# One decoder step on eight cores: two decay sums and three gate transposes moved into the following unit, 96-row gate products, weight splits and pages handed out anew

## The chip, the cores and the metric

The kernel runs as one program on the 8 cores of one Trainium2 chip, four on each die (cores 0 to 3 and 4 to 7). The metric is the device time of the slowest core in microseconds (us), from one launch. Engines are named as in the profile: PE is the matrix engine, PEld its weight loads, DVE the vector engine, ACT the scalar engine, POOL the general engine (GpSimd), SP the engine that issues most transfers.

## The reference

One step of a hybrid decoder layer, in fp32. A prompt of 1024 positions with 16 meta tokens ahead of it, and 8 samples of 4 new tokens each, go through the same layer. Cut to what matters here:

```
h  = rms_norm(x);  z = h @ w_in                       # one projection for everything
dq, dk, dv, dg, gq, gk, gv, gg, ga = split(z)
lg = log_sigmoid(ga @ gla_wa2 + gla_ba) / 16          # ga: 16 wide; lg: 4 heads x 64
# prompt, gated linear attention (4 heads, 64 x 128 state), chunk by chunk
b  = cumsum(lg);  S = exp(b_last) * S + (k * exp(b_last - b)).T @ v
o  = (q * exp(b)) @ S + causal(q * exp(b) . k * exp(-b)) @ v
# prompt, differential attention: softmax(q1 k1) - lam * softmax(q2 k2), bias by distance
# samples: the same attention over 32 cached pages of 128 positions per sample,
#          fetched through page_table (cache_k, cache_v), and over the new tokens
y  = h + concat(norm(o_d) * silu(dg), norm(o_g) * silu(gg)) @ w_out
```

Outputs are y, the new keys and values, and the gated-attention states, for the prompt and the samples.

## The kernel before

Each core computes 128 of the prompt's positions (its "own" tokens) and one sample. It needs keys, values and decays of the positions ahead of its own, so the prompt's tokens lie in SBUF as nine tiles. fp32 factors are split into a high and a low part (`wh`, `wl` for weights, `xh`, `xl` for tokens), and a product is made of the three products hi·hi, lo·hi and hi·lo.

PE's program is written out by hand, in five stages that follow each other; every engine has its own list of steps in the same order, and semaphores tie them.

**Phase A**, `keys_gates(g)` for the tiles g = 0 to 8. A unit is 24 matmuls that give gated keys and the 16 gate inputs of tile g (L774, L777 and L781, four of each per half). In the middle of unit g, between the halves, stands `logits(g-1)`: two matmuls that turn the gate inputs `ga_t` (hi, a row of ones, lo) into logits (L819 against the high part of `wa2`, L820 against its low part). After the unit come `spread_rstd`, `add_u(g-3)` (24 matmuls, L743 to L745), `suffix(g-2)` (the decay sums of tile g-2 behind each position, L833, and with the tiles before, L835; both in one bank) and `turn_ga(g)`, which transposes the gate inputs (L807). ACT takes the exponential of the decay sums (`edec`, L1322), and DVE multiplies the keys with it (`decayed_keys`, L1637; `keys_lo`, L1653). DVE also casts and subtracts the gate inputs (L1612, L1614) and makes the low parts of tokens (`x_lo`, L1605).

**Own phase**, 18 units of the own tokens (L749 and L750, 16 matmuls to a weight half). The weights come in halves of 512 KB. ACT makes their high parts, and DVE (L1587) the low ones, but for three halves that POOL makes, between gathers of cached key pages:

```
POOL_LO = [(w, 1) for w in range(3, 6)]
pool.tensor_tensor(half(1, w, x), raw_half(w, x), half(0, w, x).bitcast(F32), ALU.subtract)
```

From the ninth unit on, pages of keys that POOL has gathered (L714, a ring of 7) are scored, eight recorded matmuls of 32 columns a page (L966). Four pages are a group; group g's scores lie in bank `(3, 4, 3, 4, 3, 5, 6, 7)[g]`. ACT takes them out (`srow`, L1379), PE transposes them (L973), and ACT copies the transposed ones (`es`, L1384), which counts `es_out` up. How many pages stand in which unit is `PAGE_COUNTS`.

**Key phase**, 18 units (`key_unit(n)`, L743 to L745), whose keys DVE normalises (`kn`, L1976) and PE transposes (L1005). The remaining pages are scored after its first units. In the middle of a unit `score_new` scores the new tokens; later follow the maximum over all scores (`MXT`, `MXB`), the exponentials, their sums (L1939 on DVE, `LSB` on PE), the products inside the chunk (`chunk_products`, after the units in `A_AFTER`), whose causal masks DVE applies head by head (L1882 and seven copies L1886), `sample_products` with `sample_masks`, and, from unit 8, the pages of values (`VALUES_AFTER`, L1101).

**Value phase and projections**: values, the prompt's attention and the output projection. The change leaves these alone.

Of the kernel before, what the change touches and what calls it, by code (L numbers as in the profile page):

```python
# [32 lines left out]
NB, TS = 8, 4  # L33
# [23 lines left out]
GSTACK = 32 + 16  # L57
# [63 lines left out]
def hymba_core(nc):  # L121
# [105 lines left out]
    wa2_lo = a1.take("wa2_lo", [17, CB], F32R)  # L227
# [100 lines left out]
    whi_done, wlo_done, wlo_pool = sem("whi_done"), sem("wlo_done"), sem("wlo_pool")  # L328
# [95 lines left out]
    POOL_LO = [(w, 1) for w in range(3, 6)]  # L424

    def wait_lo(eng, g):

        by_pool = sum(1 for w, x in POOL_LO if 2 * w + x <= g)
        eng.wait_ge(wlo_done, g + 1 - by_pool)
        if by_pool:  # L430
            eng.wait_ge(wlo_pool, by_pool)
# [110 lines left out]
    A_AFTER = {6: (0, 1), 8: (2, 3)}  # L542
    OG_AFTER, ST_AFTER, GSS_AFTER = 10, 12, 14

    NEW_IN, MXT_AFTER, MXB_IN, LSB_AFTER = 6, 6, 7, 9
    VALUES_AFTER = {n: range((n - 8) * NPAGES // (NKV - 8), (n - 7) * NPAGES // (NKV - 8)) for n in range(8, NKV)}
# [45 lines left out]
    def _(sp):  # L592
# [38 lines left out]
        load_x(1)  # L631
        sp.dma_start(tab[:], tab_d).then_inc(table_in, 16)
        sp.dma_start(c4, c4_d).then_inc(table_in, 16)
        load_x(2)
        sp.dma_start(wa2b[:], wa2_d).then_inc(gate_in, 16)
# [62 lines left out]
    @block.gpsimd  # L698
    def _(pool):
        pool.wait_ge(gate_in, 16)  # L700
        pool.tensor_copy(wa2_hi[:], wa2b[:]).then_inc(gate_in, 1)
        pool.wait_ge(gate_in, 17)
        pool.tensor_tensor(wa2_lo[:], wa2b[0:17, :], wa2_hi[0:17, :].bitcast(F32), ALU.subtract).then_inc(gate_in, 1)
# [12 lines left out]


        pool.wait_ge(idx_done, 1)
        pool.wait_ge(u_done, NU)
        for p in range(NPAGES):  # L720
            if p % 2 == 0 and 1 <= p // 2 <= len(POOL_LO):
                w, x = POOL_LO[p // 2 - 1]
                pool.wait_ge(whi_done, 2 * w + x + 1)
                pool.tensor_tensor(half(1, w, x), raw_half(w, x), half(0, w, x).bitcast(F32), ALU.subtract)\  # L724
                    .then_inc(wlo_pool, 1)
            if p >= PR:
                pool.wait_ge(score_done, p - PR + 1)
# [12 lines left out]
    def _(pe):  # L740
# [20 lines left out]
        def keys_gates(g):  # L761

            j = FLOW[g]
            r = rows(j)
            if g >= 2:
                pe.wait_ge(zs_done, g - 1)
            out, last = bank[0:r, 4 + g % 2, 0:W0N], KT - 1
            pe.wait_ge(xhi_done, g + 1)
            for x in range(2):
                half_k = range(x * HK, (x + 1) * HK)  # L770
                if g == 0:
                    pe.wait_ge(whi_done, x + 1)
# [36 lines left out]
        def logits(g, suffixes):  # L809
# [7 lines left out]
            if suffixes >= 1:  # L817
                pe.wait_ge(ed_done, suffixes)
            pe.matmul(bank[0:r, 7, 0:CB], ga_t[:, g % 2, 0:r], wa2_hi[:], start=True, stop=False)  # L819
            pe.matmul(bank[0:r, 7, 0:CB], ga_t[0:17, g % 2, 0:r], wa2_lo[:], start=False, stop=True).then_inc(logit_done, 1)  # L820

        def suffix(j):
# [5 lines left out]
            if j >= 1:  # L828
                pe.wait_ge(lgsum_done, j - 1)
                pe.wait_ge(ed_done, j)  # L830
            after = cc[:, CC["suf"]] if j < NT - 1 else cx[:, CX["sufx"]]
            every = ones[:] if j < NT - 1 else cc[:, CC["onesx"]]
            ins = pe.matmul(bank[0:r, 7, CB:2 * CB], after[0:r, 0:r], lg_of(j)[0:r, :], start=True, stop=(j == 0))  # L833
            if j >= 1:
                ins = pe.matmul(bank[0:r, 7, CB:2 * CB], every[:, 0:r], lgsum[:], start=False, stop=True)  # L835
# [44 lines left out]
        for g in range(NT):  # L880
# [134 lines left out]

        def key_unit(n):
# [7 lines left out]
            for k in range(KT):  # L1024
# [13 lines left out]
        def sample_products():  # L1038

            pe.wait_ge(factor_done, 1)  # L1040
            pe.wait_ge(es_out, NG)
            for hh in range(H):
                g = slice(DK * (hh % 2), DK * (hh % 2) + DK)
                ins = pe.matmul(bank[0:TS, 5 + hh % 2, hh // 2 * TS:(hh // 2 + 1) * TS], fs[g, 1, hh // 2, :],
                                fs[g, 0, hh // 2, :], start=True, stop=True)
            ins.then_inc(a_done, 1)
# [58 lines left out]
        for n in range(NKV):  # L1105
# [7 lines left out]
            if n == 5:  # L1113
                sample_products()
# [151 lines left out]
    def _(act):  # L1266
# [50 lines left out]
        def suffix_decay(j):  # L1317
# [4 lines left out]
            act.activation(edec[0:r, :], bank[0:r, 7, CB:2 * CB], ACT.Exp, scale=1.0 / 16).then_inc(ed_done, 1)  # L1322
# [251 lines left out]
    def _(dve):  # L1574
# [32 lines left out]
        def ga_copy(g):  # L1607
# [6 lines left out]
            dve.tensor_tensor(ga_t[32:GSTACK, g % 2, 0:r], bank[0:16, 6, 0:r], ga_t[0:16, g % 2, 0:r].bitcast(F32),  # L1614
# [627 lines left out]
```

## Time and profile before

| | us |
|---|---|
| times of three runs (slowest core) | 332.72, 334.2, 357.5 |
| median | 334.2 |
| the profiled execution | 334.21 |
| its span on core 5, the slowest | 332.1 |
| spans of cores 0 to 7 | 322.5, 325.9, 323.8, 320.3, 328.0, 332.1, 326.9, 329.4 |
| busy on core 5: PE, DVE, ACT, POOL | 309.0, 192.2, 157.4, 86.5 |

The span is the time from the first to the last recorded instruction of a core; 2.1 us of the time lie around it. On core 5 phase A lasts to about 88, the own phase to 143, the key phase to 237, the value phase to 290 us.

### The profile page before, as it was taken

To read this page: it belongs to the slowest core of one execution; us is meant where nothing else is said; L and a number is where in the kernel's file an instruction comes from. 1 tells how busy PE (TensorE), PEld (TensorE's weight loads), DVE (VectorE), ACT (ScalarE), POOL (GpSimd) and SP (SyncE) were. 2 spreads that over 40 slices of the span, in tenths; PEclk is the share of its full clock that TensorE was granted. 3 is DMA by queue.
4 is the path that set the end of the run, shared out by engine and by line. 5 is a ranking of instruction groups with operands and counts; after the bars stand their busy time and mean duration, and the time that the engine had idled before them with its cause. 6 is when DMAs were issued, how large, how long until landed. Compare 5 with 4: busy or idle time off the path is not lost.

```text
span 332.1 us, 6749 instructions; the slowest of 8 cores (320.3 to 332.1 us)
## 1 busy us (share of the span) xinstructions
PE 309.0 (93%) x2681; PEld 272.9 (82%) x2681; DVE 192.2 (58%) x422; ACT 157.4 (47%) x334; POOL 86.5 (26%) x82
## 2 busy tenths in 40 slices
PE   8897999999988899997889999999998999999996
PEld 8676899897877789985679789787776888999996
DVE  3578899875687776654437752152547435452464
ACT  2777766734486355552433343224542434446330
POOL 0220022120259754656510363563000000000000
PEclk9999999999999799999999998999999999999999
DMA  7987979121458999965560353667000001442202
GB/s 205 266 287 173 200 245 227 37 67 57 120 178 253 278 306 311 318 207 182 154 225 0 90 147 104 187 153 291 2 2 5 2 0 62 162 128 63 67 0 67
DMA packets 17731, 48.40 MB, mean 146 GB/s; under 512 B 3176, under 2 KB 6592, under 8 KB 17700
## 3 DMA queue, kind: packets, MB, share of 16 engines
q1 hardware_dynamic: 12580, 31.18, 32.4%
q0 software_dynamic: 5120, 16.78, 16.6%
q8 instruction: 22, 0.36, 0.5%
q14 instruction: 9, 0.07, 0.1%
HBM read 46.54 MB, written 2.20 MB: 147 GB/s over the span
## 4 chain that ended last, share of the span: by engine, by line
PE 58%; DVE 18%; ACT 9%; issue 4%; POOL 4%; another core or an unknown queue 3%; DMA 3%; SPq 0%; DVEq 0%; ACTq 0%
PE bank L743 8%; PE bank L745 7%; PE bank L744 7%; PE bank L749 6%; PE bank L750 6%; PE bank L1207 3%; DMA xraw<-x 3%; PE bank L774 2%; POOL wl L724 2%; PE bank L1167 2%; PE bank L781 2%; PE bank L777 2%; POOL page L714 2%; ACT e L1508 2%
## 5 line engine op out<-in xcount | busy, mean ns | idle before, releaser
L743 PE MATMUL bank<-wh,xt_s 128*128 128x256 f32 x256 | 76.2, 298 | 0.0
L745 PE MATMUL bank<-wl,xt_s 128*128 128x256 f32 x256 | 72.9, 285 | 0.6 <-issue 0.6
L744 PE MATMUL bank<-wh,xt_s 128*128 128x256 f32 x256 | 72.8, 284 | 0.0
L743 PEld LDWEIGHTS bank<-wh,xt_s 128*128 128x128 f32 x256 | 49.0, 192 | 4.3 <-issue 3.6
L745 PEld LDWEIGHTS bank<-wl,xt_s 128*128 128x128 f32 x256 | 49.2, 192 | 0.8 <-issue 0.8
L744 PEld LDWEIGHTS bank<-wh,xt_s 128*128 128x128 f32 x256 | 49.2, 192 | 0.0
L1587 DVE TENSOR_TENSOR wl<-raw,wh 128x1024 fp32r<-128x1024 f32 (+1 forms) x27 | 34.1, 1266 | 19.2 <-ACT wh L1279 13.6
L714 POOL DMA_INDIRECT page<-kpool,idx x32 | 34.9, 1091 | 34.7 <-PE bank L856 14.7
L749 PE MATMUL bank<-xt_s,wh 128*128 128x264 f32 x144 | 38.9, 304 | 4.2 <-POOL wl L724 3.9
L714 POOL DMA_INDIRECT page<-vpool,idx x32 | 31.7, 989 | 41.2 <-PE bank L1101 32.4
L750 PE MATMUL bank<-xt_s,wl 128*128 128x264 f32 x144 | 36.8, 290 | 0.0
L1279 ACT ACTIVATE wh<-raw 128x1024 fp32r<-128x1024 f32 (+1 forms) x30 | 31.4, 1053 | 7.8 <-DMA raw<-w 6.1
L749 PEld LDWEIGHTS bank<-xt_s,wh 128*128 128x128 f32 x144 | 28.0, 194 | 7.1 <-issue 4.8
L750 PEld LDWEIGHTS bank<-xt_s,wl 128*128 128x128 f32 x144 | 28.0, 195 | 0.1
L1470 ACT ACTIVATE ksq<-bank 128x256 f32<-128x256 f32 (+1 forms) x18 | 6.9, 381 | 41.0 <-PE bank L745 27.6
L1970 DVE TENSOR_REDUCE kst<-ksq 128x4 f32<-128x256 f32 (+1 forms) x18 | 7.5, 418 | 30.4 <-ACT ksq L1470 29.9
L711 POOL CAST xnh<-xraw 128x1024 fp32r<-128x1024 f32 (+1 forms) x8 | 10.2, 1270 | 49.8 <-PE bank L745 44.8
L1548 ACT ACTIVATE vt<-bank,rs 128x256 f32<-128x256 f32 (+1 forms) x18 | 8.5, 472 | 29.5 <-PE bank L745 27.8
L743 PE MATMUL bank<-kh,xnh 128*128 128x256 f32 x56 | 16.1, 287 | 0.0
L1976 DVE TENSOR_TENSOR kn<-bank,kst 128x256 f32<-128x256 f32 (+1 forms) x18 | 7.6, 423 | 14.2 <-ACT kst L1476 8.7
L744 PE MATMUL bank<-kh,xnl 128*128 128x256 f32 x56 | 15.7, 281 | 0.0
L745 PE MATMUL bank<-kl,xnh 128*128 128x256 f32 x56 | 15.7, 280 | 0.0
(346 smaller groups left out, 671.2 us busy)
## 6 DMA issues: line engine op xcount, KB each, us to landing
raw<-w SPq DMA_DIRECT2D x34, 512.0 KB
xraw<-x SPq DMA_DIRECT2D x8, 512.0 KB, 10.2
xr<-xf SPq DMA_DIRECT2D x6, 512.0 KB, 11.2
raw<-w SPq DMA_DIRECT2D x2, 544.0 KB
skew_d<-band_d SPq DMA_DIRECT2D x4, 192.0 KB
xres<-xt SPq DMA_DIRECT2D x1, 528.0 KB, 3.5
yt<-ys SPq DMA_DIRECT2D x4, 132.0 KB
bias<-skew_d SPq DMA_DIRECT2D x2, 256.0 KB, 4.9
```

Of the source, the lines that this page charges most:

```text
L711: pool.tensor_copy(xnh[0:r, n % 3, :], xraw[0:r, visit(j) % NX, :]).then_inc(xn_hi, 1)
L714: pool.indirect_dma_start(page[:, n % PR, :], None, pool_d, bass.IndirectOffsetOnAxis(ap=idx[:, p:p + 1], axis=0)).then_inc(page_in[n % PR ...
L743: pe.matmul(out, ah, bh, start=start, stop=False)
L744: pe.matmul(out, al, bh, start=False, stop=False)
L745: return pe.matmul(out, ah, bl, start=False, stop=stop)
L749: pe.matmul(out, weights(0, w)[:, k, c], moving, start=start, stop=False)
L750: return pe.matmul(out, weights(1, w)[:, k, c], moving, start=False, stop=stop)
L1207: ins = pe.matmul(head_out(h), vt[0:r, i, h * DV:(h + 1) * DV], pt[0:r, PT_SLOT[h], x, :], start=(x == 0), stop=(x == NT - 1))
L1279: act.activation(half(0, w, x), raw_half(w, x), ACT.Copy).then_inc(whi_done, 1)
L1548: act.activation(vt[0:r, i, b * CB:(b + 1) * CB], v_bank(n)[0:r, :], ACT.Copy, scale=rs[0:r, KV_R, i:i + 1])\
L1587: dve.tensor_tensor(half(1, w, x), raw_half(w, x), half(0, w, x).bitcast(F32), ALU.subtract)\
L1976: dve.tensor_tensor(g4(kn[0:r, n % 3, :]), g4(bank[0:r, n % 2, 0:CB]), kst[0:r, n % 2, 2, :].unsqueeze(2).to_broadcast([r, 4, DK]), ALU.mu ...
```

## The change

1. `ga_t` and both parts of `wa2` get 96 rows (before 48, and 17 for the low part), filled with zeros where there was nothing; both gate matmuls contract all 96. The transfer of `wa2b` is 96 KB instead of 48, and is issued ahead of two tables.
2. `turn_ga` of tiles 1 to 3 stands inside the next unit, after its first four matmuls. The decay sums of tiles 0 and 1 stand in the middle of units 3 and 4, in banks 0 and 1; those of tile 1 are made with one matmul instead of two (nothing comes from the tiles before). `logits` waits for an exponential only from the third sum on. DVE's `decayed_keys` and `keys_lo` of these two tiles stand later in its list.
3. The three low parts that POOL made are made by DVE, like all others. POOL's gathers follow each other.
4. Pages of keys: 14 in the own units (before 18) and 18 in the key units, three after each of the first six. Three groups, not four, are complete in the own phase.
5. The chunk products of heads 0 and 1 stand after key unit 7 (before 6); `score_new` in unit 7 (6), the two steps of the maximum one unit later, the sums after unit 10 (9); `sample_products` moves from after unit 5 into the middle of unit 7, behind `score_new`; pages of values begin after unit 9 (8), so that 9 units hold the 32.

```diff
-GSTACK = 32 + 16
+GSTACK = 96
...
-    wa2_lo = a1.take("wa2_lo", [17, CB], F32R)
+    wa2_lo = a1.take("wa2_lo", [GSTACK, CB], F32R)
...
-    POOL_LO = [(w, 1) for w in range(3, 6)]
...
+    EARLY = 2
+
+    def decay_sums(j):
+
+        return bank[0:rows(j), j, 0:CB] if j < EARLY else bank[0:rows(j), 7, CB:2 * CB]
...
-    PAGE_COUNTS = (2, 2, 2, 2, 2, 1, 1, 2, 2, 2), (4, 4, 3, 3)
+    PAGE_COUNTS = (1, 1, 1, 1, 1, 1, 2, 2, 2, 2), (3, 3, 3, 3, 3, 3)
...
-    A_AFTER = {6: (0, 1), 8: (2, 3)}
+    A_AFTER = {7: (0, 1), 8: (2, 3)}
...
-    NEW_IN, MXT_AFTER, MXB_IN, LSB_AFTER = 6, 6, 7, 9
-    VALUES_AFTER = {n: range((n - 8) * NPAGES // (NKV - 8), (n - 7) * NPAGES // (NKV - 8)) for n in range(8, NKV)}
+    NEW_IN, MXT_AFTER, MXB_IN, LSB_AFTER = 7, 7, 8, 10
+    VALUES_AFTER = {n: range((n - 9) * NPAGES // (NKV - 9), (n - 8) * NPAGES // (NKV - 9)) for n in range(9, NKV)}
...
         for p in range(NPAGES):
-            if p % 2 == 0 and 1 <= p // 2 <= len(POOL_LO):
-                w, x = POOL_LO[p // 2 - 1]
-                pool.wait_ge(whi_done, 2 * w + x + 1)
-                pool.tensor_tensor(half(1, w, x), raw_half(w, x), half(0, w, x).bitcast(F32), ALU.subtract)\
-                    .then_inc(wlo_pool, 1)
             if p >= PR:
                 pool.wait_ge(score_done, p - PR + 1)
             gather(kpool, p, p)
...
+                if x == 0 and 2 <= g <= EARLY + 2:
+                    turn_ga(g - 1)
...
+                if x == 0 and 3 <= g <= EARLY + 2:
+                    suffix(g - 3)
                 if x == 0 and g >= 1:
                     logits(g - 1, g - 2)
...
-            if suffixes >= 1:
+            if suffixes > EARLY:
                 pe.wait_ge(ed_done, suffixes)
             pe.matmul(bank[0:r, 7, 0:CB], ga_t[:, g % 2, 0:r], wa2_hi[:], start=True, stop=False)
-            pe.matmul(bank[0:r, 7, 0:CB], ga_t[0:17, g % 2, 0:r], wa2_lo[:], start=False, stop=True).then_inc(logit_done, 1)
+            pe.matmul(bank[0:r, 7, 0:CB], ga_t[:, g % 2, 0:r], wa2_lo[:], start=False, stop=True).then_inc(logit_done, 1)
...
-            if g >= 2:
+            if g >= EARLY + 2:
                 suffix(g - 2)
             if g == 0:
                 turn_x(2)
-            turn_ga(g)
+            if g == 0 or g > EARLY + 1:
+                turn_ga(g)
...
             ga_copy(g - 1)
-            if g >= 3:
+            if g > EARLY + 2:
                 decayed_keys(g - 3)
-            if g >= 4:
                 keys_lo(g - 3)
             if g + 1 < NT:
                 x_lo(g + 1)
+            if g == EARLY + 2:
+                decayed_keys(g - 3)
+                keys_lo(g - 3)
             if g + 2 < NT:
                 weigh(g + 2)
+            if g == EARLY + 1:
+                decayed_keys(g - 3)
             log_decay(g - 1)
```

In the rows below, `lg_own` and `lg_ring` are the log decays of a tile, `wa_hi` and `wa_lo` the parts of `wa2`. First PE's list around unit 3 of phase A, where the first decay sums are made. Before:

```order
L833 MATMUL bank<-lg_own,cc_s 128x256 [waits const_in,lg_done]
L807 MATMUL bank<-cc_s,zs_ring 16x128 [waits ga_out,zs_done]
L774 MATMUL bank<-wh,xt_s 128x272 [waits xhi_done,zs_done]
L774 MATMUL bank<-wh,xt_s 128x272 x3
L777 MATMUL bank<-wh,xt_s 128x272 [waits xlo_done]
L777 MATMUL bank<-wh,xt_s 128x272 x3
L781 MATMUL bank<-wl,xt_s 128x272 x4
L819 MATMUL bank<-wa_hi,ga_t 128x256 [waits ed_done,lg_done,ga_out]
L820 MATMUL bank<-wa_lo,ga_t 128x256
```

After the change, the same place:

```order
L769 MATMUL bank<-wh,xt_s 128x272 [waits xhi_done,zs_done]
L769 MATMUL bank<-wh,xt_s 128x272 x3
L806 MATMUL bank<-cc_s,zs_ring 16x128 [waits ga_out,zs_done]
L774 MATMUL bank<-wh,xt_s 128x272 [waits xlo_done]
L774 MATMUL bank<-wh,xt_s 128x272 x3
L778 MATMUL bank<-wl,xt_s 128x272 x4
L835 MATMUL bank<-lg_own,cc_s 128x256 [waits xw_done,const_in,lg_done]
L818 MATMUL bank<-wa_hi,ga_t 128x256 [waits lg_done,ga_out]
L819 MATMUL bank<-wa_lo,ga_t 128x256
```

The transpose has moved behind the unit's first four matmuls and the decay sum behind its first twelve, and the gate matmul no longer waits for an exponential.

Next PE's list after key unit 0, where L973 is the transpose of a group's scores, `page_in` the arrival of a gathered page and `gvn_out` a result that leaves a bank free. Before:

```order
L973 MATMUL bank<-cc_s,srow 128x128 [waits srow_done]
L966 MATMUL bank<-page,qd 32x128 [waits page_in4]
L966 MATMUL bank<-page,qd 32x128 x3
L966 MATMUL bank<-page,qd 32x128 [waits page_in5]
L966 MATMUL bank<-page,qd 32x128 x3
L966 MATMUL bank<-page,qd 32x128 [waits gvn_out,page_in6]
L966 MATMUL bank<-page,qd 32x128 x3
L966 MATMUL bank<-page,qd 32x128 [waits page_in0]
L966 MATMUL bank<-page,qd 32x128 x3
L743 MATMUL bank<-wh,xt_s 128x256 [waits wlo_pool,s_out,wlo_done,whi_done]
```

After the change:

```order
L976 MATMUL bank<-cc_s,srow 128x128 [waits srow_done]
L969 MATMUL bank<-page,qd 32x128 [waits page_in0]
L969 MATMUL bank<-page,qd 32x128 x3
L969 MATMUL bank<-page,qd 32x128 [waits page_in1]
L969 MATMUL bank<-page,qd 32x128 x3
L969 MATMUL bank<-page,qd 32x128 [waits es_out,page_in2]
L969 MATMUL bank<-page,qd 32x128 x3
L738 MATMUL bank<-wh,xt_s 128x256 [waits s_out,wlo_done,whi_done]
```

Four pages have become three, and the third of them, page 16, is the first of group 4, whose bank 3 is that of group 2: it waits for `es_out`.

Last POOL's list from the start of the own phase. Before:

```order
L714 DMA page<-kpool,idx 128x512 [waits u_done,idx_done]
L714 DMA page<-kpool,idx 128x512
L724 TENSOR_TENSOR wl<-raw,wh 128x1024 [waits whi_done]
L714 DMA page<-kpool,idx 128x512 x2
L724 TENSOR_TENSOR wl<-raw,wh 128x1024 [waits whi_done]
L714 DMA page<-kpool,idx 128x512 x2
L724 TENSOR_TENSOR wl<-raw,wh 128x1024 [waits whi_done]
L714 DMA page<-kpool,idx 128x512
L714 DMA page<-kpool,idx 128x512 [waits score_done] x2
L731 MEMSET ff 128x1536
```

After the change:

```order
L714 DMA page<-kpool,idx 128x512 [waits u_done,idx_done]
L714 DMA page<-kpool,idx 128x512 x6
L714 DMA page<-kpool,idx 128x512 [waits score_done] x2
L726 MEMSET ff 128x1536
L714 DMA page<-kpool,idx 128x512 [waits score_done] x23
```

The three subtractions are gone from the list, and seven gathers follow each other with nothing between them.

## Rows read from the trace of the kernel before

**Rows 1.** Median span and granted clock of each die

```profile
die 0 (median of its cores): 323.1 us, clock 0.993
die 1 (median of its cores): 328.7 us, clock 0.992
```

**Rows 2.** Waits of PE: us in total, times, longest us

```profile
PE bank L749 <- POOL wl L724: 3.9, 3, 1.8
...
PE bank L1005 <- DVE kn L1976: 1.9, 3, 1.1
...
PE bank L833 <- DVE lg_own L1623: 1.1, 1, 1.1
...
PE bank L819 <- DVE ga_t L1614: 0.8, 1, 0.8
PE bank L1101 <- DMA page<-vpool,idx: 0.8, 1, 0.8
```

**Rows 3.** Chain that ended last, phase A: start us, us, what

```profile
58.98 0.20 DVE ga_t L1612
...
59.53 0.38 PE bank L819
...
67.25 0.31 PE bank L819
67.56 0.31 PE bank L820
67.87 0.70 PE bank L774 x4
68.57 0.50 PE bank L777 x4
```

**Rows 4.** Timeline of PE, end of phase A: start, us, instruction, idle before

```profile
86.99 1.22 PE L856 MATMUL bank<-kh,xnh 84*128 84x256 f32 x8 [0.51 <-DVE kh L1649]
```

**Rows 5.** Timeline of DVE in phase A

```profile
28.93 0.43 DVE L1637 TENSOR_TENSOR kr_own<-zs_own,edec 128x256 f32<-128x256 f32 x1 [0.82 <-ACT edec L1322]
...
34.78 0.42 DVE L1637 TENSOR_TENSOR kr_ring<-zs_ring,edec 128x256 f32<-128x256 f32 x1 [0.79 <-ACT edec L1322]
35.78 0.49 DVE L1653 SCALAR_TENSOR_TENSOR kl<-kr_ring,rs,kh 128x256 fp32r<-128x256 f32 x1 [0.58 <-ACT kh L1332]
...
41.94 0.27 DVE L1612 CAST ga_t<-bank 16x128 fp32r<-16x128 f32 x1
```

**Rows 6.** Timelines of POOL and DVE in the own phase

```profile
90.50 0.95 POOL L714 DMA_INDIRECT page<-kpool,idx  x1 [0.27 <-issue]
...
106.51 2.37 POOL L724 TENSOR_TENSOR wl<-raw,wh 128x1024 fp32r<-128x1024 f32 x1
...
92.65 1.22 DVE L1587 TENSOR_TENSOR wl<-raw,wh 128x1024 fp32r<-128x1024 f32 x1
```

**Rows 7.** One line's instructions, L1847 on DVE: durations ns min/median/max, first and last start us

```profile
L1847 DVE COPY qd<-qt x2: 171/1504/2836, 106.1 to 108.9; 64x16 f32<-64x16 f32 x2
```

**Rows 8.** One slice of the own phase: engines busy, granted clock, DMA share, GB/s

```profile
111.00:112.00 1.00, 1.00 (x8) 0.95 (x5) 0.51 (x2) 0.74 (x2) 0.98 (x1) 0.50 1.02 266
```

**Rows 9.** Timelines of PE and ACT around the end of key unit 0

```profile
145.47 1.08 PE L966 MATMUL bank<-page,qd 128*32 128x128 f32 x32
...
149.42 0.25 ACT L1384 ACTIVATE es<-bank 128x128 f32<-128x128 f32 x1
```

**Rows 10.** Timeline of DVE, key units 6 to 9

```profile
178.09 1.25 DVE L1886 COPY atl<-bank 64x64 f32<-64x64 f32 x7
...
179.70 1.25 DVE L1886 COPY atl<-bank 64x64 f32<-64x64 f32 x7
...
186.74 2.07 DVE L1939 TENSOR_REDUCE dstat<-es 128x32 f32<-128x1056 f32 x1
```

**Rows 11.** Timeline of ACT, key unit 1

```profile
152.25 0.38 ACT L1470 ACTIVATE ksq<-bank 128x256 f32<-128x256 f32 x1 [2.41 <-remote]
```

**Rows 12.** Timeline of SP's queue, start of the own phase

```profile
88.66 10.22 SPq L617 DMA_DIRECT2D raw<-w  x4
```

More of the change, by code:

```diff
@@ L327, in hymba_core @@
     xhi_done, xlo_done, xn_hi, xn_done = sem("xhi_done"), sem("xlo_done"), sem("xn_hi"), sem("xn_done")
-    whi_done, wlo_done, wlo_pool = sem("whi_done"), sem("wlo_done"), sem("wlo_pool")
+    whi_done, wlo_done = sem("whi_done"), sem("wlo_done")
     zg_done, zs_done = sem("zg_done"), sem("zs_done")
@@ L422, in raw_half @@
         return raw[:, at:at + HK * width(w)]
-    POOL_LO = [(w, 1) for w in range(3, 6)]
     def wait_lo(eng, g):
[L428 to L431, printed above, removed]
+        eng.wait_ge(wlo_done, g + 1)
     def wait_split(pe, w, x=1):
@@ L631, in _ @@
         load_x(1)
+        sp.dma_start(wa2b[:], wa2_d).then_inc(gate_in, 16)
         sp.dma_start(tab[:], tab_d).then_inc(table_in, 16)
@@ L634, in _ @@
         load_x(2)
-        sp.dma_start(wa2b[:], wa2_d).then_inc(gate_in, 16)
         load_xf(3)
@@ L702, in _ @@
         pool.wait_ge(gate_in, 17)
-        pool.tensor_tensor(wa2_lo[:], wa2b[0:17, :], wa2_hi[0:17, :].bitcast(F32), ALU.subtract).then_inc(gate_in, 1)
+        pool.tensor_tensor(wa2_lo[:], wa2b[:], wa2_hi[:].bitcast(F32), ALU.subtract).then_inc(gate_in, 1)
         for n in range(NU):
@@ L827, in suffix @@
                 pe.wait_ge(const_in, 16 * 3)
-            if j >= 1:
+            if j < EARLY:
+                pe.wait_ge(xw_done, TURNED)
+            elif j >= EARLY + 1:
+                pe.wait_ge(ed_done, j)
+            if j >= 2:
                 pe.wait_ge(lgsum_done, j - 1)
-                pe.wait_ge(ed_done, j)
             after = cc[:, CC["suf"]] if j < NT - 1 else cx[:, CX["sufx"]]
             every = ones[:] if j < NT - 1 else cc[:, CC["onesx"]]
-            ins = pe.matmul(bank[0:r, 7, CB:2 * CB], after[0:r, 0:r], lg_of(j)[0:r, :], start=True, stop=(j == 0))
-            if j >= 1:
-                ins = pe.matmul(bank[0:r, 7, CB:2 * CB], every[:, 0:r], lgsum[:], start=False, stop=True)
+            ins = pe.matmul(decay_sums(j), after[0:r, 0:r], lg_of(j)[0:r, :], start=True, stop=(j <= 1))
+            if j >= 2:
+                ins = pe.matmul(decay_sums(j), every[:, 0:r], lgsum[:], start=False, stop=True)
             ins.then_inc(d_done, 1)
@@ L1014, in score_new, with sample_products @@
             ins.then_inc(new_done, 1)
+        def sample_products():
+            pe.wait_ge(factor_done, 1)
+            pe.wait_ge(es_out, NG)
+            for hh in range(H):
+                g = slice(DK * (hh % 2), DK * (hh % 2) + DK)
+                ins = pe.matmul(bank[0:TS, 5 + hh % 2, hh // 2 * TS:(hh // 2 + 1) * TS], fs[g, 1, hh // 2, :],
+                                fs[g, 0, hh // 2, :], start=True, stop=True)
+            ins.then_inc(a_done, 1)
         def key_unit(n):
@@ L1031, in key_unit @@
                     score_new()
+                    sample_products()
                 if k == HK - 1 and n == MXB_IN:
@@ L1036, in key_unit @@
             ins.then_inc(k_done, 1)
[L1038 to L1046, printed above, removed]
         def chunk_products(heads):
@@ L1112, in _ @@
                 score_page(p)
-            if n == 5:
-                sample_products()
             if n in A_AFTER:
@@ L1321, in suffix_decay @@
                 act.wait_ge(kr_done, j)
-            act.activation(edec[0:r, :], bank[0:r, 7, CB:2 * CB], ACT.Exp, scale=1.0 / 16).then_inc(ed_done, 1)
+            act.activation(edec[0:r, :], decay_sums(j), ACT.Exp, scale=1.0 / 16).then_inc(ed_done, 1)
         def keys_hi(j):
@@ L1583, in split_lo @@
         def split_lo(w, x):
-            if (w, x) in POOL_LO:
-                return
             dve.wait_ge(whi_done, 2 * w + x + 1)
@@ L1613, in ga_copy @@
             dve.wait_ge(ga_out, 2 * g + 1)
-            dve.tensor_tensor(ga_t[32:GSTACK, g % 2, 0:r], bank[0:16, 6, 0:r], ga_t[0:16, g % 2, 0:r].bitcast(F32),
+            dve.tensor_tensor(ga_t[32:48, g % 2, 0:r], bank[0:16, 6, 0:r], ga_t[0:16, g % 2, 0:r].bitcast(F32),
                               ALU.subtract).then_inc(ga_out, 1)
@@ L1957, in _ @@
             b, i, r, t = kv_at(n)
-            if n == 6:
+            if n == NEW_IN:
                 sample_masks()
@@ L2219 @@
               "wa2b": arr(np.concatenate([arr(gla_wa2)[0], arr(gla_ba).reshape(1, CB), np.zeros((15, CB), np.float32),
-                                          arr(gla_wa2)[0]]))}
+                                          arr(gla_wa2)[0], np.zeros((48, CB), np.float32)]))}
     maps = []
```

## The prediction

> **What bounds the kernel now.** I began with the cores: the median span of die 1 is 5.6 us above that of die 0, so the slowest core, which is the time, stands on die 1 [rows 1]. PE is busy for 309.0 of 332.1 us on that core, and every stage is a list of matmuls in a fixed order, so a change is worth what it takes out of PE's time or out of its waits, and little else. The second view is that of PE's waits. The reader is to see that the largest sum is three waits of the own units for the low parts that POOL makes (3.9), and that no other reaches 2: 1.9 for normalised keys, 1.1 and 0.8 in phase A, 0.8 for a page of values [rows 2]. The third view is the chain that ended last, for the places where PE is busy but slow: around the gate matmuls [rows 3]. The fourth is the timeline of the engines that PE waits for. In phase A that is DVE: it takes the gate inputs of successive tiles at 41.94 and, two units later, at 58.98, 8.5 us a unit, while PE, where it sets the pace, needs 7.7 (59.53 to 67.25) [rows 3, 5]. So until 59.5 a shorter PE list gains nothing unless DVE is earlier too, and behind it PE counts.
>
> **1. Gate products over 96 rows.** Each of the two products with 48 and 17 rows takes 0.31, and the four matmuls behind them 0.70 where the next four of the same size take 0.50 [rows 3]. An ordinary matmul of this size comes every 0.125 (0.50 by four). So a pair costs 0.62 + 0.20 where it would cost 0.25, and 0.57 is at stake. Are 96 rows free of it? The nearest row is a matmul over 84 rows: eight of them take 1.22 with the last one's latency, some 0.13 each [rows 4]. I take 96 rows at the full gain, 0.6 a pair; the other end is no gain. Of the nine pairs two stand behind 59.53 where nothing else than PE sets the pace: −1.2.
>
> The Trainium skill, in "TensorEngine Tiling (Array Packing)", section Overview, says that a contraction of at most 64 rows can be packed, for up to twice the speed, which speaks against padding; its Key Properties say that a change of tiling mode drains the engine. The rows above agree with the second, since the price stands at the changes and two products of 48 and 17 rows are not fast; by the first alone the padding would cost a little instead of giving 0.6 a pair.
>
> **2. The early order.** DVE waited for ACT's exponential at 28.93 (0.82) and 34.78 (0.79), and for the high keys at 35.78 (0.58), 2.19 in all [rows 5]. Now `decayed_keys` of tiles 0 and 1 stands behind `x_lo` and `weigh`, and the sums come in the middle of a unit, so the exponential is there when DVE comes to it. DVE, which sets the pace until 59.5, starts its unit-4 work about 2.0 earlier (I keep 0.2 for the longer list ahead). Can PE follow? It waits 1.1 and 0.8 for DVE before 59.5 [rows 2] and saves 0.57 on each of three pairs: 3.6, more than 2.0. So −2.0 at 59.5, and phase A ends −3.2. Ends: −1.2 (DVE no earlier: the exponential only changes who waits for it) and −3.9 (2.19 and three more pairs). The added wait on `xw_done` covers something long done. SP's earlier 96 KB of `wa2b` delays two tables by a fraction of a microsecond; nothing reads them before the bias work.
>
> **3. The three low parts on DVE.** POOL takes 2.37 for one, DVE 1.22 [rows 6]; DVE is busy 58% of the span. With POOL's gone, the 3.9 of waits goes too [rows 2], but DVE gets 3 × 1.22 more in three units; laid into its list, one half is 0.3 late. −3.9 + 0.3 makes about −3.5 (−3.9 to −2.5, if each is 0.45 late).
>
> One small copy on DVE took 2.836 and its twin 0.171, beginning at 106.1 while POOL's subtraction ran from 106.51 to 108.88 [rows 6, 7]: DVE stood still for the POOL operation. The Trainium skill ("SBUF — State Buffer", section SBUF: two separate sides) calls the port pair that both share an exclusive lock held for a whole instruction; by it the gain could be larger, or gathers could block DVE's new subtractions. The sum takes neither.
>
> **4. Clock.** In the microsecond 111 to 112 the granted clock is 0.50, the lower of the two levels, right after the longest of POOL's waits (1.8) [rows 2, 8]. From 110 to 114 the four slices lose some 1.7 us. It should go with the wait: −1.7. But the new wait of step 6 is longer and can cost the same, which I give even odds: +0.9. Net −0.8 (−1.7 to 0).
>
> **5. Pages.** Four pages took 1.08 [rows 9]. They leave the own units and come back in the key units, in two more bunches than before; a change of shape costs 0.2 as in step 1 [rows 3], two edges each, less where the transfer hides: +0.4 (0 to 0.8).
>
> **6. Page 16.** This is the edit that I think costs most. Page 16, third behind key unit 0, is the first of group 4 in bank 3, and waits until ACT has copied group 2's turned scores out of it. Before, groups 0 to 3 were complete in the own phase, group 2's copy lay long back, and ACT did only group 3's at that place. Now that copy is group 2's, and ACT's list has it behind the whole key-norm work of unit 0, at 149.42, done at 149.67, while PE begins the pages at 145.47 and reaches the third 0.54 later, at 146.01 [rows 9]. Nothing between depends on PE, so it doesn't come earlier relative to PE. PE stands for 3.66; next to it, one of the three waits for normalised keys (1.9 in all, 0.6 on average, [rows 2]) is absorbed. **+3.1**, on every core (+2 to +3.7). Behind it on PE is key unit 1.
>
> **7. Decode chain.** The masks of a head cost DVE 1.61 (178.09 to 179.70), a pair 3.2. Heads 2 and 3 now stand in the DVE list right behind heads 0 and 1 and ahead of the row sums (186.74, 2.07) [rows 10], so products of heads 2 and 3 and the sums' matmul both come upon a DVE that is late. Nothing to the full pair: 0 to +3.2. I take half, +1.6, as laying the list out at these durations leaves waits of about 0.9 and 1.25, from which waits of about 0.6 that stand there before go.
>
> **8. Value pages.** 32 in 9 units, not 10: 3.6 a unit instead of 3.2. POOL issues one every 1.22 (0.95 + 0.27, [rows 6]), and PE waited once for a page, 0.8 [rows 2]. One more such wait: +0.8 (0 to +1.6).
>
> **9. Die 1.** Its cores lose time between key units 0 and 9 to transfers: ACT waits for something outside the core, 2.41, at 152.25 [rows 11]. Three pages a unit instead of four may thin that out, or more pages in the key phase may thicken it. Of the 5.6 between the dies [rows 1] I take a quarter as won, −1.5 (−3.5 to +1.1). This is the softest term.
>
> **The sum.** −3.2 − 3.5 − 0.8 + 0.4 + 3.1 + 1.6 + 0.8 − 1.5 = −3.1. The profiled execution took 334.21 (span 332.1 and 2.1 around it), the median of the runs is 334.2, so both give **331.1 us**. A measurement here tells apart about 2%, 6.7 us; by that this is no change.
>
> **Rivals.** *A clean win.* Page 16's wait is absent or covered (ACT's copy falls earlier than I read it), and half of step 7 too: 331.1 − 3.1 − 0.8 = 327.2, and with die 1's stalls gone (2 more) 325.2. For it: PE's waits are the only slack, and steps 1 to 3 remove the largest. Against: the order of both lists is plain. I put the case at 327.
>
> *Slower than before, by the burst of gathers.* POOL issued two gathers and then stood in a subtraction; now seven go out every 1.22, 8.5 us in all, 1.8 MB. At 88.66 SP queues weight halves, four in 10.22 [rows 12]. The slice with the transfers full moved 266 GB/s [rows 8], so the five gathers that come early (1.3 MB) take 4.9 us of it. ACT needs the next half at about 97.6, 9 us behind its issue. If it lands later than that, every microsecond is PE's: up to +5, 336.2. For it: full transfers at 111 already. Against: the stretch around 90 to 100 is not as full, and the same bytes are saved later.
>
> *The pages in the key phase* thicken die 1's stalls (the +1.1 end of step 9, not −1.5): 333.7.
>
> *The change doesn't do what it says in phase A*: DVE stays as late as before, −1.2 instead of −3.2: 333.1.
>
> **Chances.** The forecast 0.42, the clean win 0.2 (a third of it below 327.5 by more than a little), the burst 0.13, the pages 0.13, phase A 0.12. The range that holds 8 in 10 goes from just above the clean win's far end, 325.5, to a little above the burst's 336.2, 337, since several terms have ends of +1 or more above the value taken. Faster by over 2% means under 327.5: most of the clean win's half, and a tail of the forecast where step 6 is small, 0.18. Slower by over 2% means above 340.9, the burst together with a clock drop: 0.04. Within 2%: 0.78.
>
> **What would show it.** In the changed profile: no wait for `wl` from POOL, and L749 waiting for DVE at most 0.3; the gate pair at 0.12 each with no slow matmul behind; DVE's waits for `edec` at units 2 and 3 gone; phase A ending near 85. In the key phase one wait of L969 for `es` of 3 to 4 us behind key unit 0, on every core; small waits of the products and of the sums' matmul for DVE. A wait for raw weights near 95 would speak for the burst. Were the wait of L969 missing, I read ACT's list wrongly, and the time is near 327; were phase A not shorter, steps 1 and 2 failed.

## The result, and the profile after

The median of 20 runs is 338.14 us, against 334.16 us of 20 runs of the kernel before. The ratio is 1.0122 (95% interval 1.0097 to 1.0147): slower, by 4 us, where 3 us faster was forecast. Some executions of either kernel are in a slower state, in which the cores of one die show a clearly lower clock; the medians here count them, the ratios, intervals and clock losses leave them out. The profiled execution took 337.48, its slowest core is now core 4.

Spans and mean granted clock of the changed kernel, to be read against [rows 1]:

```profile
core 4: 335.3 us, clock 0.984
...
die 0 (median of its cores): 328.9 us, clock 0.986
die 1 (median of its cores): 333.4 us, clock 0.987
```

Die 0 is later by 5.8 us and die 1 by 4.7, and the clock is lower on both, 0.986 and 0.987 where it was 0.993 and 0.992. So the loss isn't die 1's trouble, and part of it is clock. Where it arises is read from landmarks: the same instruction on the same core in both traces, the median difference of a die's four cores, in us (minus is earlier).

| start of | die 0 | die 1 |
|---|---|---|
| own unit 0 (right behind phase A's unit 8, ahead of its last sums) | −3.0 | −3.2 |
| own unit 10 | −8.0 | −6.2 |
| ACT's square of key unit 0 | −6.3 | −5.2 |
| the same of key unit 1 | −1.3 | −2.5 |
| key unit 11 | +2.8 | +2.3 |
| key unit 17 | +6.0 | +5.3 |
| end | +5.9 | +5.2 |

The reader is to see that the changed kernel is 5 to 6 us ahead when the key phase begins, and loses 10 to 12 in the key phase alone, in three places: between key units 0 and 1, on the way to unit 11, and behind it. PE's waits on core 4 name them (us in total, times, longest; the answer to [rows 2]):

```profile
PE bank L969 <- ACT es L1386: 3.7, 1, 3.7
PE bank L818 <- DVE ga_t L1614: 3.4, 4, 1.3
PE bank L744 <- DVE wl L1587: 2.6, 5, 0.7
PE bank L1105 <- DMA page<-vpool,idx: 2.4, 3, 1.9
PE bank L1015 <- ACT es L1386: 2.4, 1, 2.4
...
PE bank L1126 <- DVE dstat L1943: 1.0, 1, 1.0
...
PE bank L1058 <- DVE atl L1890: 0.8, 1, 0.8
```

**Page 16.** The timelines of PE and ACT behind key unit 0 (start, us, instruction, idle before), the answer to [rows 9]:

```profile
139.48 0.64 PE L969 MATMUL bank<-page,qd 128*32 128x128 f32 x16
143.83 0.65 PE L969 MATMUL bank<-page,qd 128*32 128x128 f32 x8 [3.71 <-ACT es L1386]
...
143.44 0.25 ACT L1386 ACTIVATE es<-bank 128x128 f32<-128x128 f32 x1
```

PE scores two pages and then stands 3.71 us, until ACT has copied the transposed scores of group 2. The slices of a microsecond around it show what comes next (engines busy, PEclk, DMA share, GB/s; the answer to [rows 8]):

```profile
142.00:143.00 1.00, 0.00 (x0) 0.00 (x0) 0.41 (x1) 0.52 (x2) 0.53 (x1) 1.00 0.74 217
143.00:144.00 1.00, 0.17 (x4) 0.20 (x8) 0.41 (x1) 0.81 (x4) 0.00 (x0) 0.92 0.51 131
144.00:145.00 1.00, 1.00 (x10) 0.62 (x6) 0.41 (x1) 0.00 (x0) 0.22 (x1) 0.50 0.41 164
145.00:146.00 1.00, 1.00 (x6) 1.00 (x6) 0.00 (x0) 0.00 (x0) 0.72 (x1) 0.50 0.08 21
146.00:147.00 1.00, 1.00 (x7) 1.00 (x6) 0.00 (x0) 0.00 (x0) 0.00 (x0) 0.50 0.43 82
```

PE was idle through 142 and starts again at 143.83; from there the granted clock is the lower level (0.50, called half clock below) in three slices and part of two more, 3.4 us. The matmuls of key unit 1 start 0.21 us apart at it, and 0.12 apart when it is over. So a stretch of 3.4 us costs some 1.7. PE waits 3.7 on all eight cores, and all eight go to half clock, from a moment between 141.9 and 145.0; on core 1 it lasts twice as long. In the kernel before no core had it there.

**The second bank wait.** `score_new`, in the middle of key unit 7, waits until all eight groups are copied. The last page now stands behind unit 5, the scores of its group are transposed behind unit 6 (L976, 171.01 on core 4), and ACT copies them at the end of its list for unit 6:

```profile
175.06 0.34 PE L1015 MATMUL bank<-qd,kt 128*4 128x8 f32 x8 [2.37 <-ACT es L1386]
...
172.80 0.38 ACT L1472 ACTIVATE ksq<-bank 128x256 f32<-128x256 f32 x1 [2.41 <-remote]
...
174.66 0.27 ACT L1386 ACTIVATE es<-bank 128x128 f32<-128x128 f32 x1
```

The copy is late twice over: it ends ACT's list, and that list begins late, after a wait for something outside the core (the kind of [rows 11]). On die 0, where ACT has no such wait at this place, `score_new` waits 0.5 to 0.6; on die 1 2.3 to 2.5. In the kernel before, where ACT stands like this too, PE waited for the normalised keys instead: L1005 1.9 to 2.4 for `kn` on the cores of die 1, and 1.0 on die 0. In the changed kernel these waits are 0 to 0.4. So the 2.4 is a new place more than a new loss: the landmarks of die 1 move only from −0.6 to 0.0 between ACT's squares of units 6 and 8.

**Phase A.** The gate pair and what stands behind it, timeline of PE, the answer to [rows 3]:

```profile
64.48 0.28 PE L818 MATMUL bank<-wa_hi,ga_t 96*128 96x256 f32 x1
64.60 0.28 PE L819 MATMUL bank<-wa_lo,ga_t 96*128 96x256 f32 x1
64.72 0.67 PE L769 MATMUL bank<-wh,xt_s 128*128 128x272 f32 x4
65.23 0.66 PE L774 MATMUL bank<-wh,xt_s 128*128 128x272 f32 x4
```

The two products start 0.12 apart and the four matmuls behind take 0.51, not 0.70: the whole 0.57 a pair is gained. The timeline of DVE, the answer to [rows 5]:

```profile
29.97 0.42 DVE L1637 TENSOR_TENSOR kr_own<-zs_own,edec 128x256 f32<-128x256 f32 x1
...
33.93 0.42 DVE L1637 TENSOR_TENSOR kr_ring<-zs_ring,edec 128x256 f32<-128x256 f32 x1
34.92 0.48 DVE L1653 SCALAR_TENSOR_TENSOR kl<-kr_ring,rs,kh 128x256 fp32r<-128x256 f32 x1 [0.58 <-ACT kh L1334]
```

The two waits for `edec` (0.82 and 0.79) are gone, the 0.58 for the high keys is not. PE waits more often for the gate inputs (3.4 in four waits, before 0.8 in one): DVE sets the pace now in more units.

### The profile page after: what moved, and what is told of

It is laid out like the page before. It is cut to its first block, busy times and chain, and to the rows that moved or that the text cites. A ratio compares the mean times of both kernels' runs of the same rounds, so it can differ in the third digit from the quotient of the medians.

```text
span 335.3 us, 6667 instructions; the slowest of 8 cores (326.9 to 335.3 us)
## 1 busy us (share of the span) xinstructions
PE 307.9 (92%) x2679; PEld 273.8 (82%) x2679; DVE 191.0 (57%) x425; ACT 156.8 (47%) x334; POOL 82.9 (25%) x79
## 4 chain that ended last, share of the span: by engine, by line
PE 55%; DVE 23%; ACT 8%; DMA 7%; issue 5%; POOL 1%; another core or an unknown queue 1%; SPq 0%; DVEq 0%; ACTq 0%
PE bank L738 9%; PE bank L740 9%; PE bank L739 8%; PE bank L744 4%; DVE wl L1587 4%; PE bank L745 4%; DMA page<-vpool,idx 3%; PE bank L1209 3%; DMA xraw<-x 3%; PE bank L1169 2%; DMA raw<-w 2%; PE bank L969 2%; PE bank L1105 2%; ACT e L1510 1%; PE bank L1183 1%
## 5 line engine op out<-in xcount | busy, mean ns | idle before, releaser
L738 PE MATMUL bank<-wh,xt_s 128*128 128x256 f32 x256 | 77.6, 303 | 0.0
L740 PE MATMUL bank<-wl,xt_s 128*128 128x256 f32 x256 | 74.1, 289 | 0.0
L739 PE MATMUL bank<-wh,xt_s 128*128 128x256 f32 x256 | 74.0, 289 | 0.0
L738 PEld LDWEIGHTS bank<-wh,xt_s 128*128 128x128 f32 x256 | 50.5, 197 | 5.1 <-issue 4.3
L739 PEld LDWEIGHTS bank<-wh,xt_s 128*128 128x128 f32 x256 | 50.5, 197 | 0.0
L740 PEld LDWEIGHTS bank<-wl,xt_s 128*128 128x128 f32 x256 | 50.4, 197 | 0.0
L714 POOL DMA_INDIRECT page<-kpool,idx x32 | 36.7, 1146 | 51.8 <-PE bank L969 32.4
L1587 DVE TENSOR_TENSOR wl<-raw,wh 128x1024 fp32r<-128x1024 f32 (+1 forms) x30 | 36.8, 1228 | 21.4 <-ACT wh L1281 15.5
L744 PE MATMUL bank<-xt_s,wh 128*128 128x264 f32 x144 | 37.9, 298 | 3.0 <-DVE wl L1587 2.6
L745 PE MATMUL bank<-xt_s,wl 128*128 128x264 f32 x144 | 35.9, 284 | 0.0
L711 POOL CAST xnh<-xraw 128x1024 fp32r<-128x1024 f32 (+1 forms) x8 | 11.8, 1469 | 46.6 <-PE bank L740 39.9
L969 PE MATMUL bank<-page,qd 128*32 128x128 f32 x256 | 11.4, 284 | 5.2 <-ACT es L1386 3.7
```

The costliest lines, as they stand in the source:

```text
L714: pool.indirect_dma_start(page[:, n % PR, :], None, pool_d, bass.IndirectOffsetOnAxis(ap=idx[:, p:p + 1], axis=0)).then_inc(page_in[n % PR ...
L738: pe.matmul(out, ah, bh, start=start, stop=False)
L739: pe.matmul(out, al, bh, start=False, stop=False)
L740: return pe.matmul(out, ah, bl, start=False, stop=stop)
L744: pe.matmul(out, weights(0, w)[:, k, c], moving, start=start, stop=False)
L745: return pe.matmul(out, weights(1, w)[:, k, c], moving, start=False, stop=stop)
```

## The experiments

The ratio is to the kernel before on the same chip, with its 95% interval. "Lost to the clock" is the mean of (1 − mean clock) × span over all cores of the executions that the ratio counts; the kernel before has 1.9 to 2.0 by it on every chip.

| run | us | ratio | lost to the clock, us |
|---|---|---|---|
| the changed kernel | 338.1 | 1.0122 (1.0097 to 1.0147) | 4.7 |
| bank | 332.8 | 0.9977 (0.9941 to 1.0012) | 2.4 |
| act_first | 334.1 | 1.0011 (0.9984 to 1.0037) | 2.5 |
| both_cures | 332.5 | 0.9932 (0.9895 to 0.9970) | 1.6 |
| pages_old | 330.0 | 0.9897 (0.9851 to 0.9943) | 1.9 |
| values_old | 334.7 | 0.9965 (0.9925 to 1.0006) | 3.7 |
| key_phase_only | 342.4 | 1.0264 (1.0204 to 1.0324) | 6.2 |
| early | 332.0 | 0.9930 (0.9895 to 0.9966) | 2.1 |
| pad | 332.7 | 0.9963 (0.9931 to 0.9996) | 2.2 |
| splits | 330.7 | 0.9920 (0.9877 to 0.9962) | 1.0 |
| early_and_splits | 328.6 | 0.9860 (0.9818 to 0.9903) | 1.0 |
| wait_alone | 334.1 | 0.9970 (0.9931 to 1.0010) | 4.1 |

These runs stood on three chips, on which the kernel before took 333.8, 333.8 and 335.2 us, so runs of different chips are compared by their ratios. Theory A and B are those of the expectation that stands ahead of each result.

**Cures for the waits.** One line changes the bank of page 16's group:

```diff
-        return (3, 4, 3, 4, 3, 5, 6, 7)[g]
+        return (3, 4, 3, 4, 5, 3, 6, 7)[g]
```

> The changed kernel with one line more: groups 4 and 5 exchange their banks (3, 4, 3, 4, 5, 3, 6, 7), so page 16 needs only gvn_out, which lies long back. Theory A (the wait for the shared bank is the largest part of the loss, and each wait of this length is followed by 3.4 us at half clock): the 3.7 us wait of the first page of group 4 is gone, and with it the slow clock at 142 to 145 us on every core; 338.1 - 3.7 - 1.7 = 332.7, if nothing takes their place. Theory B (the key phase is slow because 18 pages instead of 14 load the transfers there): the wait moves to the page's arrival or to the next units, and the time stays within 1 us of 338.

Measured 332.8, 1.4% or 4.9 us below the changed kernel by the ratios: theory A. That is the whole of what the change had lost: by its interval, 0.9977 can't be told from the kernel before. On core 1, the slowest, the wait of L969 is gone and the clock is whole where it was 0.50:

```profile
PE bank L818 <- DVE ga_t L1614: 3.7, 4, 1.3
PE bank L744 <- DVE wl L1587: 2.6, 5, 0.7
PE bank L1015 <- ACT es L1386: 2.5, 1, 2.5
```
```profile
143.00:144.00 1.00, 0.33 (x4) 0.20 (x2) 0.64 (x2) 0.61 (x3) 0.48 (x1) 1.00 0.69 217
144.00:145.00 1.00, 1.00 (x27) 0.74 (x25) 0.27 (x2) 0.39 (x1) 0.00 (x0) 1.00 0.72 127
145.00:146.00 1.00, 1.00 (x15) 0.93 (x8) 0.34 (x1) 0.60 (x3) 0.94 (x1) 1.00 0.56 219
```

No core has half clock between 138 and 150 us. `score_new`'s wait stays: 1.6 to 2.5 on die 0, which is the later die on this chip, and there half clock begins on all four cores between 169.1 and 172.1 us; 0.5 to 0.6 on die 1, and no half clock there.

The second cure moves ACT's copy of the transposed scores ahead of the rest of its work for a key unit:

```diff
             act.activation(ksq[0:r, :], bank[0:r, n % 2, 0:CB], ACT.Square).then_inc(ksq_done, 1)
+            if n in TURN_S_AFTER:
+                turned_scores_out(TURN_S_AFTER[n])
...
-            if n in TURN_S_AFTER:
-                turned_scores_out(TURN_S_AFTER[n])
```

> The changed kernel, banks as changed, but ACT copies the turned scores out right behind the first square of a key unit, not behind its whole key-norm work. Another cure for both bank waits, without moving a page. Theory A (the banks are held by late copies): page 16 waits under 1 us instead of 3.7, score_new not at all instead of 2.4, no half clock at 142 to 145 us; about 338 - 3 - 2.4 - 2 x 1.7 = 329 to 331. Theory B (the place of the pages or their traffic costs): as the run with exchanged banks or slower, 333 to 338.

Measured 334.1, which is in theory B's range, but not for theory B's reason: the cure did only half of what was expected of it. Page 16 still waits 2.5, where under 1 was expected.

```profile
141.85 0.25 ACT L1386 ACTIVATE es<-bank 128x128 f32<-128x128 f32 x1
...
142.24 0.66 PE L969 MATMUL bank<-page,qd 128*32 128x128 f32 x8 [2.51 <-ACT es L1386]
```

Key unit 0 is one of the two narrow ones, whose square stands behind a copy and a sum on DVE, so the square itself is late. I had taken it for an ordinary unit. The 2.5 stands on all eight cores, and seven of them go to half clock with it. `score_new`'s wait is at most 0.8.

Both together:

> The changed kernel with both cures: groups 4 and 5 exchange banks, and ACT copies turned scores early. Theory A: no wait over 2 us for a bank is left, 332.8 - 2.4 - 1.7 x (the share of cores that still had half clock behind score_new) = 329.5. It stays above 328.6 by what the decode chain's place and the 9 units of value pages cost. Theory B (18 pages in the key phase cost by themselves): 331.5 or more.

Measured 332.5, ratio 0.9932, which is 331.9 against 334.2. That is theory B's side: 0.4 above its bound of 331.5, and 2.4 above theory A's 329.5, which the interval (330.7 to 333.2) leaves out. So with no long bank wait left the key phase of the changed kernel still costs 0.7% over early_and_splits (below). Theory B gave the 18 pages as the reason, and this run doesn't show that: the chain's place and the nine units of values are in it too. PE's waits there are short ones (on core 7 the products for `atl` 0.8, sums 1.0, value pages 1.8 in four; on other cores up to 1.6 for a single page). The step from bank, 0.9977, to 0.9932 is 1.5 us for curing `score_new`'s wait, with intervals that overlap.

**The change in parts.** With the page counts of before in the changed kernel:

> The changed kernel with the page counts of before (18 in the own units, then 4, 4, 3, 3). It takes away the wait for group 2's bank and also the 2.4 us wait of score_new for the last group's copy, since the last page stands two units earlier. Theory A (two bank waits and the half clock behind each): 338.1 - 3.7 - 2.4 - 2 x 1.7 = 330.6. Theory B (traffic of the pages): about the same gain, but with the waits for remote and for pages in key units 1 to 6 gone rather than the two bank waits; told apart by the run with exchanged banks.

Measured 330.0: as theory A. One effect was not foreseen. PE's waits for low parts are shorter here, to be read against the changed kernel's row above (2.6, 5 times):

```profile
PE bank L744 <- DVE wl L1587: 1.2, 3, 0.5
```

The pages in the own units gave DVE time. In the changed kernel four fewer take 1.1 us out of PE's list, and 1.4 comes back as waits for DVE.

With the pages of values from unit 8 as well:

> The changed kernel with the page counts of before and the pages of values from unit 8 again; the decode chain as changed. The run with page counts alone gave 330.0, and with chain, sample products and values of before 328.6. If the pages of values are the rest (PE waited 2.3 and 1.2 us for one of them there): 328.6. If the chain is (products of heads 2 and 3 wait 1.0, sums 1.1 for DVE): 330.0.

Neither: 0.9965, above pages_old (the intervals just touch). The pages of values now stood one unit too early for the exponentials:

```profile
PE bank L1105 <- ACT es L1465: 2.8, 1, 2.8
```

It stands on all eight cores, and all eight go to half clock, beginning between 174.7 and 185.3 us, from 1.5 us before the end of the wait to 1.5 behind. So the run says nothing on what the nine units cost, but it shows that values from unit 8 don't go with `score_new` in unit 7. That pages after unit 5 need `score_new` in unit 7 is read from the order of the lists and was not run.

The key phase's edits alone, on the kernel before:

> The kernel before with only the edits behind phase A that aren't the splits: page counts, decode chain, sample products, values from unit 9. If parts add up: the changed kernel is 9.2 us above the kernel with the other edits alone, so 334 + 9.2 = 343, with both bank waits (3.7 and 2.4) and half clock behind them. Theory B (the loss needs the earlier phase A or the burst of gathers): 336 or less.

342.4 against 343: the loss needs neither the early phase A nor the burst of gathers. The parts multiply: this ratio times that of early_and_splits below is 1.0264 × 0.9860 = 1.0120, and the changed kernel has 1.0122. The waits on core 5:

```profile
PE bank L749 <- POOL wl L724: 3.9, 3, 1.8
PE bank L966 <- ACT es L1383: 3.7, 1, 3.7
PE bank L1012 <- ACT es L1383: 2.1, 1, 2.1
```

Then the other side, each on the kernel before. Phase A's edits:

> The kernel before with the edits of phase A alone (96 rows, the two sums and three transposes early); POOL keeps its three low parts; pages, decode chain and values as before. Landmarks put phase A 3.0 us earlier on every core in the changed kernel. Theory A (PE carries it to the end): 334.2 - 3.0 = 331.2. Theory B (given back behind, as weights or pages then come late relative to PE): over 333.

The low parts on DVE:

```diff
-    POOL_LO = [(w, 1) for w in range(3, 6)]
+    POOL_LO = []
```

> The kernel before with only the three low parts moved from POOL to DVE. PE's waits for low parts were 3.9 us from POOL and are 2.6 from DVE in the changed kernel, so 1.3 of wait goes, and with the longest wait (1.8) the half clock near 110 us, 1.7 where it stood. Theory A: 334 - 1.3 - 1.7 = 331. Theory B (the clock has nothing to do with that wait): 332.7, and cores with half clock near 95 to 112 us as before.

Both of these:

> The kernel before with the edits of phase A and the three low parts on DVE; pages, decode chain, sample products and values as before. Theory A: the landmarks of the changed kernel have the own phase 2.2 (die 1) to 3.3 us (die 0) earlier beyond phase A, part of which is the four pages that left (1.1); so 334.2 - 3.0 - 1.5 = 329.7. Theory B (gathers in a burst delay weights or block DVE): no gain over the edits of phase A alone, 331 or more.

Measured 332.0, 330.7 and 328.6. The second and third are on theory A's side (the third is better than its 329.7); the first lies between its two theories, nearer to 331.2 than to 333. The product of the first two ratios (0.993 × 0.992 = 0.985) is about the third, 0.986. In splits PE waits 1.2 for low parts, as in pages_old, and no core has half clock between 85 and 140 us, where five of eight had it in the trace of before. early_and_splits beats both kernels: 1.4% faster than before, 2.6% than the changed one.

The gate products alone (the `GSTACK` lines of the change):

> The kernel before with only the 96-row gate products. Theory A (a change between few and many rows costs 0.2 each way): both gate matmuls at 0.12 us instead of 0.31 and the four behind at 0.50 instead of 0.70; gain only where DVE doesn't set the pace, tiles 7 and 8: 1.2 us at the end of phase A, 333 in all. Theory B (the order alone made the 3.0 us of phase A): no gain.

332.7. Its landmark at own unit 0 is −2.0 and −2.2 us, not −1.2; the pair is at 0.12 and 0.13 in the chain:

```profile
66.23 0.12 PE bank L819
66.35 0.13 PE bank L820
```

So of phase A's 3.0 to 3.2 two thirds are the padding, and by subtraction one third the order, which was not run alone.

**The wait by itself.** early_and_splits, with nothing but a wait:

```diff
             for p in PAGES_AFTER.get(n, ()):
+                if n == 0 and p == PAGES_AFTER[0][2]:
+                    pe.wait_ge(es_out, GOWN)
                 score_page(p)
```

> The kernel of the run with early edits and splits (328.6 us, no core at half clock before its end), with one wait more and nothing else: ahead of the third page behind key unit 0 PE waits until ACT has copied the last turned scores. Pages, banks and chain are those of before. Theory A (the wait of the changed kernel costs its own length and is followed by half clock): a wait of 3.7 us there, half clock from about 143 us on all eight cores, 328.6 + 3.7 - 0.5 + 1.7 = 333.5. Theory B (the half clock at that place in the changed kernel comes from the load, not from the wait): 331.8 and no more slow stretches than without it. Theory C (later waits for transfers absorb it): 330 or less.

Measured 0.9970 against 0.9860 without it (on another chip), 3.7 us, with intervals that don't touch; by ratio 333.2, as theory A (333.5). The wait and the clock behind it come to 5.3 us at their place, so part of that is taken up later. The slices on core 5:

```profile
143.00:144.00 1.00, 0.00 (x0) 0.00 (x0) 0.49 (x2) 0.41 (x2) 0.65 (x1) 1.00 0.66 213
144.00:145.00 1.00, 0.11 (x4) 0.11 (x8) 0.29 (x1) 0.96 (x4) 0.00 (x0) 0.68 0.57 111
145.00:146.00 1.00, 1.00 (x17) 0.58 (x17) 0.54 (x2) 0.00 (x0) 0.15 (x1) 0.50 0.57 221
```

and its wait:

```profile
144.89 1.08 PE L969 MATMUL bank<-page,qd 128*32 128x128 f32 x16 [3.62 <-ACT es L1389]
```

All eight cores wait 3.6 and go to half clock, from a moment between 140.5 and 145.9, four of them for twice 3.4 us; in the same place early_and_splits has none (slowest core, core 1):

```profile
144.00:145.00 1.00, 0.82 (x15) 0.68 (x18) 0.54 (x2) 0.00 (x0) 0.88 (x1) 1.00 0.61 234
145.00:146.00 1.00, 0.30 (x11) 0.14 (x4) 0.00 (x0) 0.00 (x0) 0.07 (x1) 1.00 0.75 224
```

## Why the prediction was wrong

The sum was −3.1; the runs' medians are +4.0 apart, 7.1 away, and outside the range (up to 337).

**Steps 1 and 2, phase A: total right, parts not.** −3.2 forecast, −3.0 and −3.2 measured. The padding gave 2.0 to 2.2 where 1.2 was taken, since the pairs ahead of 59.5 counted too: pad is 1.0 to 1.2 us ahead at that pair already. The order gave 1.0 where 2.0 was taken. Two errors cancel, so the agreement of the total is luck. Key Properties in the Trainium skill, "TensorEngine Tiling (Array Packing)", has a change of tiling mode drain the engine, and the trace agrees: with 96 rows the pair comes at 0.12 us each and the slow matmuls behind it are gone.

**Step 3, the low parts: mis-sized by 2.3.** Forecast: 3.9 of waits go and 0.3 comes. Measured: 2.6 comes. Nearly half of it (1.2) DVE would cost in any case, as splits shows; the other 1.4 is the cover that four pages gave and that step 5 counted as free.

**Step 4, the clock: the step that failed most.** I gave the new wait even odds of costing 1.7 us of clock on top of its own 3.7. It did so on all eight cores. Half clock came again behind `score_new`'s wait on two cores, and behind single waits of 1.6 to 2.1 us for pages of values on three. On four cores it also came between 193 and 200 us, over 5 us behind the nearest wait of PE (1.0 us), and the cause of that is open; one core of the kernel before had it there too. The time lost to the clock rose from 1.9 to 4.7 us a core, where the forecast let it fall by 0.8: 3.6 of the 7.1. wait_alone shows the wait as the cause: one wait more, and 1.0 becomes 4.1.

**Step 5: incomplete.** The +0.4 for two more bunches was not measured by itself; the cover that it left out is under step 3.

**Step 6, page 16: right in place, price and reach.** 3.66 forecast, 3.71 measured, on every core. But I looked at this semaphore for one waiting place only. `score_new` waits on the same one for all groups, 0.5 us on die 0 and 2.4 on die 1, and the sum has no term for it. Net of the waits for `kn` that it replaces it is worth less than 2.4: 1.5 by bank against both_cures. It was to be seen in the order of the lists: the last page behind unit 5, the copy at the end of unit 6, the wait in the middle of unit 7.

**Step 7, decode chain: right.** Waits of 0.8 and 1.0 (forecast 0.9 and 1.25).

**Step 8, value pages: too small.** 2.1 to 2.6 in two or three waits on cores 0 to 4, where the same cores had 0 to 1.6 before. On core 4, now the slowest, it is +2.4, above the upper end of 1.6; cores 5 to 7 wait 0.4 or less for such a transfer, and 1.0 to 1.4 at the same place for nothing that the profile names.

**Step 9, die 1: no relief in sum.** ACT's waits for something outside the core add up to 10.1 in three on core 4, as before. The one of [rows 11], in key unit 1, is gone (PE stands at page 16 just before it), and others stand in units 4 and 6 (3.52 and 2.41). What they wait for isn't shown by any run. The dies are 4.5 apart, not 5.6, since die 1 loses less at page 16: 2.7 between key units 0 and 1 where die 0 loses 5.0. Waits that stood there before (keys 2.4 in three on core 4) are absorbed, where step 6 took off only 0.6. That helps to keep the total at +4.0, below the plain sum of these misses.

**The rivals.** The burst of gathers didn't happen: splits has the same burst and is faster, 0.992. The clean win and the late phase A didn't either: page 16's wait is there, and phase A is 3.0 to 3.2 us shorter. That the pages in the key phase cost something by themselves is not excluded by both_cures. The kernel is slower by a mechanism of the forecast's own list, repeated at a second place and lengthened by the clock. What the nine units of values and the chain's new place cost by themselves stays open between 0.4% (pages_old over early_and_splits, 1.4 us, whose intervals overlap) and the 0.7% of both_cures, which has the page counts in it too.

## What to carry to other kernels

When steps are moved so that one comes closer to the release it waits for, look up every place that waits on that semaphore, not only the first: the price can repeat. Count a long wait of PE as its length plus what the clock takes behind it, here 3.7 plus 1.7 at its place. Of that 5.4, 4.9 came back when the wait was taken away (bank), and 3.7 was lost when a like wait was added alone (wait_alone). Work that leaves a stage takes its cover with it: before you book the gain, ask which other engine used that time.

## What the runs showed of the hardware

- Where half clock followed a long wait of PE, it began from 1.5 us ahead of the wait's end to 1.7 behind, and how often it came differs with the wait. Behind the waits of 3.6 to 3.7 us at page 16 it came on 8 of 8 cores in three kernels (the changed one, key_phase_only, wait_alone), behind 2.8 in values_old on 8 of 8, behind 2.5 in act_first on 7 of 8, behind 1.6 to 2.5 at `score_new` on 9 of 12 (2 of 4 in the changed kernel, 4 of 4 in bank, 3 of 4 in key_phase_only); behind the 1.5 to 1.8 us for normalised keys in early_and_splits on none of three; behind the 0.6 to 0.7 us that bank waits in place of the 3.7, on none. It also came with no long wait near it: at 198.4 us on core 4 of the changed kernel, 5.4 us behind a wait of 1.0.
- Two matmuls over 96 rows cost 0.12 us each where those over 48 and 17 rows cost 0.31 each and 0.2 more for the next.
- Three subtractions of 2.37 us on POOL, with 3.9 us of waits of PE for them, cost more than the same three on DVE at 1.22 each: 1.2 of waits remain, and the clock's loss falls from 1.95 to 1.0 us (splits).
